# The gain and offset of two layer norms, moved from VectorE to GpSimd

### Which function is being tuned?

```python
def layer_norm(x, g, b):
    mu = jnp.mean(xf, axis=-1, keepdims=True)
    var = jnp.mean(jnp.square(xf - mu), axis=-1, keepdims=True)
    y = (xf - mu) * lax.rsqrt(var + LN_EPS)
    return (y * g + b).astype(x.dtype)

for layer in range(DEPTH_2):                      # 2 layers
    ...
    x = layer_norm(DEEPNORM_ALPHA * x + mix, ln1_g[layer], ln1_b[layer])
    ffn = swiglu(...) if layer % 2 == 0 else moe_swiglu(...)
    x = layer_norm(DEEPNORM_ALPHA * x + ffn, ln2_g[layer], ln2_b[layer])
    if layer == N_A_LAYERS - 1:
        shared = shared_key_value(x, w_kv_shared, cos, sin)
```

### What does the change do?

For the norms a0 and b0 the product with the gain and the sum with the offset are issued on GpSimd, once the turned copy is ready (`("x", ln, 7)`); those of a1 stay on VectorE. The generator that spread the operations over VectorE's other work is gone. The loads of the gains for b0 and a1 move to earlier places in SyncE's order.

```diff
-    def dve_rows_weighed(q, ln, c):
+    def rows_weighed(q, ln, c):
 
         q.wait_ge(("z", ln, c, 1), ("in", "gains", ln))
         q.e.tensor_tensor(xr[:, c, :], xv[:, c, :], gains[:, 0, :], ALU.mult).then_inc(*q.did(("y0", ln, c)))
-        yield
         q.wait_ge(("y0", ln, c))
         q.e.tensor_tensor(xr[:, c, :], xr[:, c, :], gains[:, 1, :], ALU.add).then_inc(*q.did(("y", ln, c)))
-        yield
-
-    def dve_both_weighed(q, ln):
-
-        for c in range(2):
-            yield from dve_rows_weighed(q, ln, c)
+
+    def pool_norm(q, ln):
+
+        q.wait_ge(("x", ln, 7))
+        for c in range(2):
+            rows_weighed(q, ln, c)
...
     def pool_layer0(q):
         q.wait_all("mlp")
         q.e.memset(zp[:, :, 0:2], 0.0).then_inc(*q.did(("zp0",)))
+        pool_norm(q, "a0")
         q.mark("layer0")
...
     def dve_dense(q):
-        rest = dve_both_weighed(q, "a0")
...
-            if j >= 2:
-                next(rest, None)
...
     def pool_dense(q):
+        pool_norm(q, "b0")
         q.mark("dense")
...
     def dve_layer1(q):
-        rest = dve_both_weighed(q, "b0")
...
-            if r:
-                next(rest)
...
-            else:
-                next(rest)
         dve_low(q, W.at[("qm", 1), 0] + 2)
-        next(rest)
-        next(rest, None)
...
-        for _ in dve_both_weighed(q, "a1"):
-            pass
+        for c in range(2):
+            rows_weighed(q, "a1", c)
...
-            elif i == W.at["dg", 6] + NRAW:
+            elif i == W.at["dg", 2] + NRAW:
                 sp_gains(q, "b0", ("ln2_g_2", "ln2_b_2"), 0, ("y", "a0", 0), ("y", "a0", 1))
-            elif i == W.at[("o", 1), 3]:
+            elif i == W.at["vx", 1] + NRAW:
                 sp_gains(q, "a1", ("ln1_g_2", "ln1_b_2"), 1, ("y", "b0", 0), ("y", "b0", 1))
```

### Where does the old version spend its time?

One profiled execution on the slowest core, in us unless ns is written; L12 is line 12 of the kernel. 1 busy time (PEld: TensorE's weight loads), 2 busy tenths in 40 slices (PEclk: granted clock), 3 DMA queues, 4 the chain that ended last, 5 costly groups with the idle time before them and its releaser, 6 DMA issues.

```text
span 1903.2 us, 28098 instructions
## 1 busy us (share of the span) xinstructions
PE 1828.4 (96%) x12098; PEld 1669.1 (88%) x12098; DVE 1393.7 (73%) x1618; ACT 1075.0 (56%) x1186; POOL 115.3 (6%) x122
## 2 busy tenths in 40 slices
PE   7899988999999998999999899999999999999997
PEld 6899987999999998999998888888888888888885
DVE  5796386567666566655575689898988898888886
ACT  6653334446554334544344477676767676777674
POOL 0343152000000000000000000000000000000000
PEclk9899989999999999999997889999999999999998
DMA  8232223365555564565644269989998999999993
GB/s 273 89 112 79 77 79 111 128 216 162 184 194 181 178 198 135 172 205 183 194 145 144 89 219 367 378 310 373 356 374 313 375 352 375 337 347 371 359 368 126
DMA packets 278652, 438.99 MB, mean 231 GB/s; under 512 B 10261, under 2 KB 171624, under 8 KB 278392
## 3 DMA queue, kind: packets, MB, share of 16 engines
q1 hardware_dynamic: 278520, 437.11, 66.4%
HBM read 436.04 MB, written 1.05 MB: 230 GB/s over the span
## 4 chain that ended last, share of the span: by engine, by line
PE 83%; DVE 6%; ACT 2%; POOL 1%; issue 1%; DVEq 0%; ACTq 0%; POOLq 0%
PE bank L427 24%; PE bank L429 24%; PE bank L428 24%; DVE ring_r L417 1%; PE bank L2809 1%; PE bank L2333 1%; PE bank L2756 1%; PE bank L1755 1%; ACT hi_ring L402 1%; PE bank L1308 1%; PE bank L1300 1%; POOL arena L1547 0%; PE bank L2323 0%; PE bank L2904 0%; DVE arena L1669 0%
## 5 line engine op out<-in xcount | busy, mean ns | idle before, releaser
L417 DVE TENSOR_TENSOR ring_r<-ring,hi_ring 128x2048 fp32r<-128x2048 f32 (+1 forms) x404 | 912.5, 2284 | 264.9 <-ACT hi_ring L402 264.7
L402 ACT CAST hi_ring<-ring 128x2048 fp32r<-128x2048 f32 (+1 forms) x407 | 763.3, 1904 | 134.2 <-PE bank L429 133.6
L427 PE MATMUL bank<-hi_ring,arena_r 128*128 128x512 f32 (+1 forms) x1776 | 614.0, 346 | 1.1 <-DVE arena_r L507 1.1
L428 PE MATMUL bank<-ring_r,arena_r 128*128 128x512 f32 (+2 forms) x1784 | 611.9, 343 | 0.0
L429 PE MATMUL bank<-hi_ring,arena_r 128*128 128x512 f32 (+1 forms) x1776 | 609.4, 343 | 0.0
L427 PE MATMUL bank<-ring_r,hi_ring 128*128 128x256 f32 (+1 forms) x1400 | 403.3, 288 | 8.6 <-DVE ring_r L417 2.7
L428 PE MATMUL bank<-ring_r,hi_ring 128*128 128x256 f32 (+1 forms) x1400 | 399.0, 285 | 0.0
L429 PE MATMUL bank<-ring_r 128*128 128x256 f32 (+1 forms) x1400 | 398.7, 285 | 0.0
L427 PEld LDWEIGHTS bank<-hi_ring,arena_r 128*128 128x128 f32 x1776 | 334.9, 189 | 43.4 <-DVE ring_r L417 2.9
L428 PEld LDWEIGHTS bank<-ring_r,arena_r 128*128 128x128 f32 (+1 forms) x1784 | 336.3, 189 | 39.9
L429 PEld LDWEIGHTS bank<-hi_ring,arena_r 128*128 128x128 f32 x1776 | 334.8, 189 | 40.9
(11 more groups left out here) (390 smaller groups left out, 1624.3 us busy)
## 6 DMA issues: line engine op xcount, KB each, us to landing
ring<-in_w_gu_moe SPq DMA_DIRECT2D x176, 1024.0 KB, 6.2
ring<-in_w_down_moe SPq DMA_DIRECT2D x88, 1024.0 KB, 5.6
ring<-in_w_in SPq DMA_DIRECT2D x32, 1024.0 KB, 5.4
ring<-in_w_gu_dense SPq DMA_DIRECT2D x22, 1024.0 KB, 5.2
ring<-in_w_up SPq DMA_DIRECT2D x16, 1024.0 KB, 5.4
ring<-in_w_down SPq DMA_DIRECT2D x16, 1024.0 KB, 5.1
ring<-in_w_in_a SPq DMA_DIRECT2D x10, 1024.0 KB, 5.5
ring<-in_w_o SPq DMA_DIRECT2D x8, 1024.0 KB, 5.3
```

Of the source, the lines that this page charges most:

```text
L402: q.e.copy(hi_ring[:, b:b + m], ring[:, a:a + m]).then_inc(*q.did(("hi", of.tag, i)))
L417: q.e.tensor_tensor(ring_r[:, a:a + m], ring[:, a:a + m], hi_ring[:, b:b + m].bitcast(F32), ALU.subtract).then_inc(*q.did(("lo", of.tag, i)))
L427: q.e.matmul(ps, a[0], b[0], start=first, stop=False)
L428: q.e.matmul(ps, a[0], b[1], start=False, stop=False)
```

### How fast was the old version?

| what | before |
|---|---|
| median of 3 runs | 1905.03 us (1899.87 to 1914.39) |
| the profiled execution, its own time | 1905.03 us |
| its span in the profile | 1903.2 us |
| TensorE matmul busy | 1828.4 us (96%) |
| VectorE busy | 1393.7 us (73%) |
| ScalarE busy | 1075.0 us (56%) |
| GpSimd busy | 115.3 us (6%) |
| mean granted TensorE clock | 0.976 of full |

### What did the forecast say?

The prediction took TensorE to set the pace in the dense stage and second layer. With nothing removed from the path beyond perhaps 1 us and nothing added, it forecast 1904 us, range 1894 to 1914 us.

### Faster or slower?

New time over old: 1.0059, so slower.

| what | before | after |
|---|---|---|
| median of 20 runs each | 1904.61 us | 1914.02 us |
| range of the runs | 1894.77 to 1915.79 us | 1908.87 to 1929.01 us |
| ratio after to before, 95% interval | | 1.0059 (1.0042 to 1.0077) |
| the profiled execution, its own time | 1905.03 us | 1917.44 us |
| its span | 1903.2 us | 1915.6 us |

The medians differ by 9.4 us, and by the ratio of the comparison the change made the kernel slower by 0.59%, about 11 us, though VectorE's busy time fell by 7.1 us (1393.7 to 1386.6 us). First the page of the kernel after: the busy time of its engines, and the shares of the chain that ended last by engine.

A forecast was written before the change was run, and what follows sets the result against it.

The forecast's parts named there:

- TensorE sets the pace in these stages: Dense stage and second layer's projections: TensorE busy 172.00 of 172 us and 34.00 of 34 us, near full granted clock.
- VectorE's eight operations are not on the path: Dense stage and second layer: eight gain and offset operations, 9.7 us of VectorE's busy time, none on the end-setting path.
- GpSimd's rate: Moved gain and offset work: an estimated 2.6 us per 128x1024 operation on GpSimd, 10.5 us for one norm's four.
- GpSimd's work adds nothing to the path: After norms a0 and b0: GpSimd's eight operations add nothing; the first four's result is wanted only late in the dense stage.
- The term put at nothing: Dense stage and second layer: what GpSimd's moved work adds to the path, forecast as nothing.
- the second layer's rope products would not be late for lack of GpSimd: Second layer: GpSimd's norm work ends near 963 us, well ahead of its first rope product at 977.1 us.
- the earlier gain loads cost nothing: Gain loads moved earlier: their buffer is free by then, and nothing is added to the path.
- The strongest way to the other side: Both stages: four GpSimd operations take about 27 us, rope products and weight splits slow, up to 10 us lost, about 1915 us.

### Why was the prediction wrong?

The main cause of the slowdown: GpSimd's mark of the end of a stage came to stand behind its new work, and ScalarE begins the next stage with a wait for the marks of all engines. ScalarE stood 10.6 us at the start of the dense stage and 10.6 us at the start of the second layer, waiting for GpSimd; its weight rounding stands behind that wait, so TensorE ran out of split blocks, and the two stages took 201.83 and 68.51 us instead of 192.76 and 63.74 us. With GpSimd's marks set ahead of the same work the stages took 192.76 and 63.78 us. With no work moved at all, but GpSimd held for 11.47 us ahead of the marks, they took 200.46 and 69.53 us, and the time rose by 0.80% (0.53 to 1.06%), against 0.59% (0.42 to 0.77%) for the change.

- That TensorE sets the pace in these stages, and that VectorE's eight operations are not on the path: right. Taking them off brought nothing: with the marks ahead, TensorE was busy 190.04 of 192.76 us in the dense stage and 63.30 of 63.78 us in the second layer's projections, against 190.04 of 192.76 us and 63.26 of 63.74 us before.
- GpSimd's rate: the forecast of 2.6 us for one 128x1024 operation was close for one by itself (2.40 us). It was scaled from a 128x512 operation of 1.31 us, which is a product and not a sum, as the prediction called it; here a product and a sum by themselves both took 2.40 us. Beside a weight split of VectorE a sum took 4.33 us, so by an estimate 1.93 us of each hold come from the two engines holding each other up. The four of a norm took 11.6 us against 10.5 us forecast, and began at 765.6 us rather than near 759 us, since they wait for the last low part of the turned rows; those of the second norm ran from 967.4 to 979.1 us and not from 952 to 963 us.
- That GpSimd's work adds nothing to the path, because its result is wanted only late in the dense stage, so that the time stays at 1904 us: this is the step that failed. It is right of the result, but what the next stage wants at its start is not the rows in `xr`; it is the mark of GpSimd's end. The term put at nothing measured 9.07 us in the dense stage and 4.77 us in the second layer. The prediction asked who reads the data, and not who waits for the engine. Before the change GpSimd had no work just ahead of these two marks, and ScalarE waited there for TensorE (4.0 and 5.5 us). The diff itself shows the order, work and then mark, in both of GpSimd's functions.
- That the second layer's rope products would not be late for lack of GpSimd: right. With the marks ahead GpSimd was done with the norm, but for a small write, at 978.6 us and then waited 5.88 us for TensorE before its first rope product.
- That the earlier gain loads cost nothing: right for the two stages. With the marks ahead they took 192.76 and 63.78 us with the loads early, and 192.76 and 63.79 us with the loads in their old places.
- The strongest way to the other side, GpSimd at its worst rate beside a busy VectorE with up to 10 us lost, named 1915 us, near the measured 1914.02 us. That is luck, as the mechanism was another: GpSimd took 11.6 us for a norm and not about 27 us, and though VectorE's weight splits did slow beside it (with the marks ahead up to 3.32 us in the dense stage and 4.16 us in the second layer, for 2.29 us), TensorE lost no more there than before the change.

What stays open: with both marks ahead of the work the kernel timed at 1.0027 (0.9994 to 1.0060) with the gain loads early and at 1.0015 (0.9987 to 1.0044) with the loads in their old places, with medians 10.8 and 3.3 us above the kernel before. Both intervals hold 1, and the two stages are as long as before, so a cost left in them was not found; that the whole time comes back is not shown, and a small cost or gain elsewhere is not excluded. In the profile after, the rest of the span after the second layer's projections was 2.17 us shorter; stretches of the attention there ran at other granted clocks (0.75 from 1015 to 1084 us before, 0.87 from 1029.6 to 1094 us after). That the change causes this was not shown.

### What carries over to other kernels?

When work moves to an idle engine, ask not only who reads the result but who waits for that engine: a barrier that counts its position in its queue turns off-path work into a wait for everybody. Put the end mark before work that the next stage does not need, and let the true readers wait for their own event. Cutting both traces at the same instructions decides a 10 us question here where the total time varies by 20 us from run to run.

### What did the runs show of the hardware?

GpSimd and VectorE held each other up when both read two operands from SBUF. VectorE's weight splits in the kernel after, from its timeline:

```profile
766.80 3.32 DVE L417 TENSOR_TENSOR ring_r<-ring,hi_ring 128x2048 fp32r<-128x2048 f32 x1 [1.32 <-ACT hi_ring L402]
781.15 2.29 DVE L417 TENSOR_TENSOR ring_r<-ring,hi_ring 128x2048 fp32r<-128x2048 f32 x1 [11.03 <-ACT hi_ring L402]
```

GpSimd's first product ran from 765.56 to 767.98 us. VectorE's split started at 766.80 us and took 3.32 us, 1.03 us more than the next one alone, and 1.2 us of it lay beside the product. GpSimd's next operation started at 768.05 us, before the split's end at 770.12 us, and took 4.33 us for 2.40 us: 1.93 us more, about the 2.07 us that the split still needed. The numbers look like one waiting for the other's end rather than both slowing down. The kernel with both marks ahead repeats the pattern: a split that began beside GpSimd's sum, 2.01 us ahead of the sum's end, took 4.16 us, 1.87 us more; a VectorE difference of 128x256 with both inputs in SBUF took 1.75 us for 0.42 us beside another sum, while two operations ahead of it that read one input from a PSUM bank took 0.74 us together, as before the change (0.75 us). The Trainium skill ("SBUF — State Buffer", section "Who interferes with whom") says that a VectorE instruction with two inputs in SBUF contends with a GpSimd instruction that reads SBUF; the trace agrees, with 3.32 and 4.33 us.

Small writes on GpSimd, listed at 99 ns each, followed each other every 33 ns (346 in 11.47 us). The listed duration times the number is not the time that they take together.
